# A mixture-of-experts stage with TensorE's order changed: the next expert's gate and up products ahead of an expert's hidden transposes and down product

**Trace summary.** The page is one execution under the profiler, slowest core; times in us unless marked ns, Lnnn a source line. Parts: engine busy times, 40 slices in busy tenths (PEclk is TensorE's granted clock), DMA queues, the critical chain, the costliest instruction groups (busy, mean ns, idle before and its releaser), DMA issues.

```text
span 1048.8 us, 12987 instructions
## 1 busy us (share of the span) xinstructions
PE 849.6 (81%) x5199; PEld 599.9 (57%) x5199; DVE 362.7 (35%) x561; ACT 202.9 (19%) x344; POOL 108.5 (10%) x170
## 2 busy tenths in 40 slices
PE   3999999998993999679258888888887877787750
PEld 2999999998993999678123333333332322333320
DVE  5256769999643543121710000000000000000008
ACT  6322234222231332021301111110101001000003
POOL 3000003000000000000011111111111111110104
PEclk9999999999997899889669999999999999999985
DMA  8522232232226432510769999999999999999935
GB/s 262 193 81 69 73 93 63 82 87 82 71 61 215 151 91 87 210 56 1 275 248 410 420 419 419 419 419 419 420 419 420 420 420 419 420 420 420 414 142 208
DMA packets 97738, 262.70 MB, mean 250 GB/s; under 512 B 6795, under 2 KB 67015, under 8 KB 72549
## 3 DMA queue, kind: packets, MB, share of 16 engines
q1 hardware_dynamic: 91397, 250.87, 61.6%
q0 software_dynamic: 6288, 11.05, 2.9%
HBM read 256.61 MB, written 13.74 MB: 258 GB/s over the span
## 4 chain that ended last, share of the span: by engine, by line
PE 71%; DVE 13%; issue 7%; DMA 7%; ACT 2%; DVEq 0%; SPq 0%; POOLq 0%; POOL 0%; ACTq 0%
PE ps L624 22%; PE ps L815 22%; PE ps L835 12%; PE ps L691 8%; DVE yc L1134 5%; PE ps L806 2%; DMA xn_rows<-xn 2%; DVE w_low L1085 2%; PE ps L826 2%; DMA w_raw<-in_w_in 1%; DVE hid L1442 1%; DMA x<-in_x_prompt 1%; DMA pair_raw<-in_w_out 1%; DVE x L1467 1%; PE ps L735 1%
## 5 line engine op out<-in xcount | busy, mean ns | idle before, releaser
L815 PE MATMUL ps<-room,xgT 128*64 128x512 f32 x1024 | 234.1, 610 | 29.3 <-issue 28.5
L624 PE MATMUL ps<-x_high,w_high 128*128 128x272 f32 x640 | 176.3, 293 | 19.2 <-DVE w_low L1085 17.3
L815 PEld LDWEIGHTS ps<-room,xgT 128*64 128x64 f32 x1024 | 87.5, 141 | 172.7 <-issue 172.7
L624 PE MATMUL ps<-x_low,w_high 128*128 128x272 f32 x640 | 174.9, 292 | 0.0
L1435 DVE TENSOR_TENSOR xgT<-ps,norm_g 128x512 f32<-128x512 f32 x32 | 22.1, 691 | 433.6 <-PE ps L806 433.6
L835 PE MATMUL ps<-room,hT 128*64 128x512 f32 x512 | 125.2, 632 | 16.3 <-issue 15.2
L624 PE MATMUL ps<-x_high,w_low 128*128 128x272 f32 x640 | 134.3, 291 | 0.0
L624 PEld LDWEIGHTS ps<-x_high,w_high 128*128 128x128 f32 x640 | 122.8, 192 | 19.8 <-DVE w_low L1085 17.5
L624 PEld LDWEIGHTS ps<-x_low,w_high 128*128 128x128 f32 x640 | 122.7, 192 | 0.1
L624 PEld LDWEIGHTS ps<-x_high,w_low 128*128 128x128 f32 x640 | 101.6, 191 | 0.0
L1085 DVE TENSOR_TENSOR w_low<-w_raw,w_high 128x1024 fp32r<-128x1024 f32 x64 | 64.9, 1019 | 90.6 <-ACT w_high L873 90.4
(11 more groups left out here) (255 smaller groups left out, 905.6 us busy)
## 6 DMA issues: line engine op xcount, KB each, us to landing
room<-in_w_up_e SPq DMA_DIRECT2D x32, 2048.0 KB, 33.7
room<-in_w_gate_e SPq DMA_DIRECT2D x32, 2048.0 KB, 34.0
room<-in_w_down_e SPq DMA_DIRECT2D x32, 2048.0 KB, 33.9
w_raw<-in_w_in SPq DMA_DIRECT2D x40, 512.0 KB, 3.8
pair_raw<-in_w_out SPq DMA_DIRECT2D x4, 1024.0 KB, 5.2
y_back<-expert_rows SPq DMA_DIRECT2D x4, 1024.0 KB, 8.5
x<-in_x_prompt SPq DMA_DIRECT2D x4, 512.0 KB, 10.4
pair_raw<-in_w_in SPq DMA_DIRECT2D x2, 1024.0 KB, 5.0
```

Source lines behind the costliest of these rows:

```text
L624: last = pe.matmul(ps[:, 2 * r + half, 0:HT], w[:, k], part[:, k, half * HT:(half + 1) * HT], start=(k == 0 and len(parts) == 2 and part i ...
L815: last = pe.matmul(ps[g * CAP:(g + 1) * CAP, 2 + s].rearrange("p (m f) -> p m f", m=2), xgT[s][:, k % 4, (k // 4) * CAP:(k // 4 + 1) * CAP ...
```

**Timings so far.**

- time, median of 3: 1,048.33 us (1,047.65 to 1,050.16)
- the profiled execution: 1,050.63 us, span 1,048.8 us
- TensorE busy: 849.6 us, 81%
- VectorE, ScalarE, GpSimd busy: 35%, 20%, 10%
- DMA, mean over the span: 250 GB/s
- weight pieces of the experts: 96 of 2,048 KB, about 34 us from issue to landing
- silu (L1037), output copy (L1049): 0.38, 0.59 us each
- the first gate_up starts, the last down ends: 539.6 us, 1,014.0 us

**Reference program.**

```python
h = x + mixer(rms_norm(x, g1))
# experts, for every block of rows that are routed to expert e
xb = x_pad[tok_b]                                           # gather
hb = jax.nn.silu(xb @ w_gate_e[e]) * (xb @ w_up_e[e])       # 1024 -> 512
out = (hb @ w_down_e[e]) * gate_b[:, None]                  # 512 -> 1024
y = jnp.zeros((n + 1, d)).at[row_tok].add(out)              # scatter
...
y_prompt = rms_norm(h + y, final_norm_g)
```

**Patch.** TensorE's loop over the experts has each expert's hidden transposes and down product in a function `finish`, which is called for expert e-1 behind gate_up(e) and turn_rows(e+1), and for the last expert behind the loop. The other engines' programs stay.

```diff
         pe.wait_ge(routed, 1)
         turn_rows(0, 0, 0, None)
+        def finish(e):
+            s = e % 2
+            turn_hidden(e, s, e // 2, e - 1 if e >= 2 else None)
+            i = 3 * e + 2
+            pe.wait_ge(piece_loaded[piece_slot(i)], 16 * (i // NPIECE + 1))
+            down(e, s, e - 1 if e >= 2 else None, dn_view(piece_slot(i)))
+
         for e in range(NE):
             s = e % 2
             for i in (3 * e, 3 * e + 1):
                 pe.wait_ge(piece_loaded[piece_slot(i)], 16 * (i // NPIECE + 1))
             gate_up(e, s, e - 1 if e >= 2 else None, gu_view(piece_slot(3 * e), piece_slot(3 * e + 1)))
             if e + 1 < NE:
                 turn_rows(e + 1, 1 - s, (e + 1) // 2, e if e >= 1 else None)
-            turn_hidden(e, s, e // 2, e - 1 if e >= 2 else None)
-            i = 3 * e + 2
-            pe.wait_ge(piece_loaded[piece_slot(i)], 16 * (i // NPIECE + 1))
-            down(e, s, e - 1 if e >= 2 else None, dn_view(piece_slot(i)))
+            if e > 0:
+                finish(e - 1)
+        finish(NE - 1)
```

**Forecast.** The gather loop, not the weight transfers, was to bound the kernel: down(0) ending at 563.3 us plus 29 turns of 16.0 gives 1,028.5, the tail 1,046.6 against 1,014.0 before, so +32.6: 1,081 us, range 1,064 to 1,089.

**After the run.** The kernel now needs 7.5% more time.

The kernel takes 1,127.83 us (median of 4, 1,122.81 to 1,130.03) against 1,048.44 us before: ratio 1.0747, 95% interval 1.0718 to 1.0777, so 79 us slower. The profiled execution has a span of 1,128.2 us at a mean granted clock of 0.89 (before 1,048.8 us at 0.934).

The account below looks back on a forecast made before the run.

Parts of the forecast that it names:

- this loop: Down(e-2), scatter, gather(e+1), row transposes, next down product: 10.5 us to the landing, 3.4 more than gate_up covers.
- The rival: Follow-up runs' competing story: late-freed down slots make loads leave in bursts and transfers run dry; no chance given.
- the turn of the loop: One round from down product to next down product: 16.0 us, above the 15.0 us of an expert's weight transfers.
- down end to gather issue: From the end of a down product to GpSimd's issue of the next gather: 3.6 us.
- gather to landing: In the loop, the gather's landing at 6.9 us, plus 0.1 us before the row transposes.
- the stretch behind the loop: After down(29): gate_up(31) 7.1, expert 30's finish 4.7, expert 31's output copy, silu and product 1.6, its finish 4.7 us.
- The gather's latency: GpSimd's gather of hidden rows was taken to land in 6.9 us under load, as read before the change.
- The strongest counter-case: Gathers land in 4.4 us, the turn is 13.5 us, transfers set the pace: 1,048 us; not slower had chance 0.05.
- The tail: Reordered work of the last two experts, at the kernel's end: about 5 us.
- the saved waits: TensorE's 32.2 us of waits for hidden rows were mostly slack beside the weight transfers, so removing them earns little.

**Why the direction was right and the size was not.**

**The main cause of the 79 us is a loop that the new order closes.** TensorE's row transposes of expert e+1 wait for a gather that GpSimd issues behind the scatter of expert e-2, and that scatter needs the down product of e-2. In the new order only one gate and up product (7.1 us) stands between that down product and the row transposes, and the path over output copy, scatter and gather takes 10.9 us. TensorE waited for gathered rows 28 times, 114.5 us in all, and the next down product stood behind the wait. The prediction named this loop, and the runs bear it out: with each gather issued one place earlier the kernel took 1,058.5 us, and with the row transposes moved behind the down product 1,058.2 us, both 69 to 70 us under the 1,127.8. The weight transfers, which had set the pace before at 420 GB/s, were full again in both (419 GB/s from 600 to 660 us with the earlier gathers, 378 in the changed kernel). The rival, that the slots of the down pieces come free later and the transfers run dry for that reason, does not hold: with the earlier gathers the slots still came free as late, and the transfers were full.

**The size was off by 47 us (1,081 forecast, 1,128 measured): the step that failed is the turn of the loop, taken as 16.0 us with TensorE's operations at the lengths that they had in the kernel before.** The measured turn is 17.9 us (down products end at 562.1 and 1,063.8 us, 28 turns). Its terms are means over the chain; the last column is a run with 34 useless transposes of the identity in each wait, which leave TensorE hardly idle:

| term | forecast, us | measured, us | with the wait filled, us |
|---|---|---|---|
| down end to gather issue | 3.6 | 3.6 | 3.6 |
| gather to landing | 7.0 | 7.3 | 7.3 |
| row transposes | 0.7 | 1.0 | 0.73 |
| hidden transposes | 0.5 | 0.4 | 0.24 |
| hidden copy | 0.5 | 0.5 | 0.5 |
| down product | 3.7 | 5.1 | 3.66 |
| sum | 16.0 | 17.9 | 16.0 |

The down product is the mis-sized term, 1.4 of the 1.9 us; the row transposes and the gather are 0.3 each. In the turn from 811.6 us on TensorE stands still for 4.2 us at a granted clock of 1.00, and the clock is 0.50 (1.2 of 2.4 GHz) when it starts again, through the row transposes and most of the down product. All 28 waits were 3.7 to 5.0 us long, and all 28 down products behind them took 4.4 to 6.0 us. Gate_up runs at full clock again, but it is hidden under the gather: the low clock falls on just the stretch that is not hidden. With the 34 transposes in the wait the clock was 1.00 from 600 us on, every down product took 3.65 to 3.67 us, the turn was 16.0 us and the kernel 1,084.4 us, 43 us less with more work in it and 3 us from the forecast. The Trainium skill, "TensorE: Matmul & The Clock Gate", section "HAM oscillation — how this bites in real kernels", describes this pattern of a wait for a transfer followed by a slow burst in every tile. The trace agrees in that a slow down product stands behind each of the 28 waits.

A sign of it stood in the trace of the kernel before, and the prediction did not price it: 5 of its 32 down products took 5.3 us. This one began at a granted clock of 0.50:

```profile
579.45 5.27 PE L835 MATMUL ps<-room,hT 128*64 128x512 f32 x16 [0.51 <-issue]
```

Only two waits, of 1.1 and 0.5 us, stood between it and the row transposes ahead of it. So a long wait is not needed for a low clock, and how much idle time brings it on stays open. What the runs show is that it came in all 28 turns with waits of about 4 us, in 18 of 28 with 20 transposes (2.4 us) in each wait, and in none with 34 (3.9 us).

The 47 us add up so: 28 turns at 1.9 us more are 54 us. The last turn was 4 us shorter than forecast, the first down product ended 1.2 us earlier, the stretch behind the loop took 17.6 us instead of 18.1, and the forecast's 1,028.5 us for the down product of expert 29 lies 1.2 us above 563.3 us and 29 turns of 16.0.

**The gather's latency was right within 0.4 us.** The forecast took the 6.9 us read before the change, and 7.3 stood in the loop, with the clock low or full, so that part does not come from TensorE's clock. The strongest counter-case, gathers landing in 4.4 us and the transfers setting the pace, did not come: inside the loop none landed under 6.9 us. One landing of 2.8 us fell at the end, when no weights were left to load, and TensorE did not wait for it: the last turn took 12 us, where the forecast had counted 16.

**The tail was right in kind.** The prediction put about 5 us there for expert 30's finish (its hidden transposes, hidden copy and down product) and a serial output copy and silu ahead of expert 31's own. With the loop opened by earlier gathers, the kernel stayed 10 us over the time before, and its trace 7.7 us over the trace before. The trace accounts for these 7.7 us: gate_up(31) starts 0.7 us later (1,002.0 against 1,001.3), and from there to the end of the last down product it is 19.6 us instead of 12.7, of which 1.7 us are gate_up(31) at the lower clock after a wait of 3 us. Putting expert 30's finish back ahead of gate_up(31) gave back only 3 us, to 1,055.4 us; the other 7 us over the kernel before were not tested further.

**That the saved waits were worth nothing was right.** Before the change TensorE waited 32.2 us for the hidden rows, after it 1.5 us. Even with the loop open by earlier gathers that did not show as time: the kernel is still 10 us slower than before, and the waits ahead of gate_up, where the weights are due, grew from 28.5 to 64.7 us, by about as much as was saved. The waits moved to the next limit, the transfers.

**What to carry to other kernels.**

When work is moved back in one engine's order, follow what it releases: here a down product also released a scatter, and behind that, in another engine's queue, the gather that TensorE needed next. Reordering one engine wants the queues of the others reordered with it. And when a new wait of some microseconds appears ahead of work on TensorE, expect a low clock in what stands behind it: here the row transposes took 1.0 us instead of 0.7 and the down product 5.1 instead of 3.65. Look in the trace before for the same operation at the low clock, which gives a price for it.

**What the runs showed of the hardware that was not expected.**

- Useless work can pay: 34 identity transposes (3.9 us) in each wait made the kernel 43 us faster than the same kernel without them. 20 of them (2.4 us; 1.8 us stayed idle in the turn looked at) gave only 10 us, with 10 of the 28 down products of the loop at full clock. Nine wider products in the same wait (4.15 us) did no better than the 34 transposes (1,082.7 against 1,084.4 us).
- In the stretch from 600 to 660 us a gather from GpSimd took 6.9 us before the change, beside weight pieces that were 23 to 26 us on their way, and 7.2 us after it, where those took 11 to 18 us. It took 2.8 us with no weights in flight. So the load cost it about 4 us, and a longer backlog on the other queue nothing that shows. The Trainium skill, "DMA: Bandwidth & Descriptors", section "Queues, rings and completion order", has each DMA engine take the queues in turn. The traces agree in that the gather took 6.9 and 7.2 us at different backlogs.
